# A hybrid decoder layer on eight cores: fewer experts cast ahead of time, and rings of other lengths

### Which function is being tuned?

```python
h = rmsnorm(x, g_mix)
proj = h @ w_in                                   # -> q | k | v | lru_x | lru_gate
attn = sliding_window_attention(rope(q), rope(k), v, sinks)    # 8 heads of 64, 2 kv heads, window 128
lx   = causal_depthwise_conv(lx, conv_w, conv_b)               # 4 taps, 512 channels
lru  = rg_lru(lx, ...) * gelu(lg)                              # recurrence along the tokens
x = x + concat(rmsnorm(attn), rmsnorm(lru)) @ w_out

h2 = rmsnorm(x, g_ffn)
# 4 groups of 8 experts: the best group, in it the 2 best experts of each token
x = x + sum over the 2 experts e of  w[e] * ((silu(h2 @ w_gate[e]) * (h2 @ w_up[e])) @ w_down[e])
                                                  # w_gate, w_up: 1024 x 512, w_down: 512 x 1024, float32
x = x + sigmoid(rmsnorm(x, g_ple) @ w_ple_gate) * (p @ w_ple_proj)
return rmsnorm(x, g_final)
```

### Which lines change?

Ten experts are cast instead of sixteen. The five casts behind blocks 1 to 3 are as many as before; behind the tiles of the own blocks there are now five, after tiles 0, 3, 5, 8 and 10, where before there was one after each of the tiles 0 to 10. Which experts have a cast copy changes from 0, 1, 2 and every odd one to 27 to the list in the diff. The ring `F10`, which holds the tiles of `x`, `h2` and its transpose, grows from 10 to 14 tiles of 1024 words; the rings `F5` and `H5`, for the recurrence and the attention, shrink.

```diff
-        F10 = R.pool(S, "f1024", 1024, 10)
+        F10 = R.pool(S, "f1024", 1024, 14)
         F64 = R.pool(S, "f640", 640, 3)
         H10 = R.pool(S, "b1024", 512, 7)
-        F5 = R.pool(S, "f512", 512, 14)
-        H5 = R.pool(S, "b512", 256, 22)
+        F5 = R.pool(S, "f512", 512, 12)
+        H5 = R.pool(S, "b512", 256, 14)
...
-        PC = sorted([0, 2] + [E for E in range(1, 28, 2)])
+        PC = [0, 1, 2, 6, 9, 13, 16, 20, 23, 27]
...
                     router_tile(gt - 16, xs[t], mt)
-                    if gt - 16 <= 10:
+                    if gt - 16 in (0, 3, 5, 8, 10):
                         precast(1, mt)
```

### What does the profiler show before the change?

The page is one execution under the profiler, slowest core; times in us unless marked ns, Lnnn a source line. Parts: engine busy times, 40 slices in busy tenths (PEclk is TensorE's granted clock), DMA queues, the critical chain, the costliest instruction groups (busy, mean ns, idle before and its releaser), DMA issues.

```text
span 1551.4 us, 24781 instructions; the slowest of 8 cores (1510.9 to 1551.4 us)
## 1 busy us (share of the span) xinstructions
PE 1103.8 (71%) x7772; PEld 716.7 (46%) x7772; DVE 733.3 (47%) x1283; ACT 727.7 (47%) x1376; POOL 491.0 (32%) x576
## 2 busy tenths in 40 slices
PE   2456389724972598870597999988989896852882
PEld 1123145413541354450475776766767674530341
DVE  4899877534752388437421222211212221116983
ACT  4888977625662488620142333332333332313652
POOL 3231132311221133130333433433434353111673
PEclk9767669856985598775698999999999998885986
DMA  9999995997699769935197898998788899568422
GB/s 224 217 142 136 110 106 89 139 135 102 84 136 136 107 90 132 167 129 189 29 237 180 214 219 208 220 241 226 185 227 200 224 162 167 148 214 306 163 109 110
DMA packets 74560, 254.32 MB, mean 164 GB/s; under 512 B 23735, under 2 KB 30647, under 8 KB 56000
## 3 DMA queue, kind: packets, MB, share of 16 engines
q0 software_dynamic: 43984, 134.60, 56.7%
q1 hardware_dynamic: 30448, 118.13, 23.0%
HBM read 434.85 MB, written 120.59 MB: 358 GB/s over the span
## 4 chain that ended last, share of the span: by engine, by line
PE 36%; DMA 26%; issue 12%; DVE 11%; ACT 6%; POOL 4%; another core or an unknown queue 4%; SPq 1%; DVEq 0%; ACTq 0%; POOLq 0%
PE ps L1377 14%; DMA sb_R<-h2scr,sb_R 7%; DMA sb_R<-xin 7%; PE ps L1349 7%; DMA xscr<-sb_R 3%; DMA sb_R<-w_pp 3%; PE ps L966 3%; DMA h2scr<-sb_R 2%; PE ps L1332 2%; PE ps L750 2%; DMA sb_R<-yscr 1%; DVE sb_R L1483 1%; POOL sb_R L1524 1%; PE ps L1003 1%
## 5 line engine op out<-in xcount | busy, mean ns | idle before, releaser
L1377 PE MATMUL ps<-sb_R 128*128 128x256 bf16 x3008 | 347.6, 277 | 6.2 <-DMA sb_R<-wall,sb_R 4.7
L1377 PEld LDWEIGHTS ps<-sb_R 128*128 128x128 bf16 x3008 | 298.7, 99 | 56.2 <-issue 7.1
L1382 DVE TENSOR_TENSOR sb_R<-sb_R,ps 128x512 bf16<-128x512 f32 x94 | 64.6, 688 | 317.7 <-PE ps L1377 269.1
L1359 POOL DMA_INDIRECT yscr<-sb_R x94 | 94.6, 1007 | 337.7 <-DVE sb_R L1356 296.8
L1349 PE MATMUL ps<-sb_R 128*128 128x512 bf16 x752 | 178.2, 390 | 0.8
L1381 ACT ACTIVATE sb_R<-ps 128x512 f32<-128x512 f32 x94 | 56.1, 597 | 258.1 <-PE ps L1377 209.5
L1335 ACT COPY sb_R<-ps 128x1024 bf16<-128x1024 bf16 x94 | 95.2, 1012 | 133.7 <-PE ps L1332 130.0
L1356 DVE COPY sb_R<-ps 128x512 f32<-128x512 f32 x94 | 64.9, 691 | 175.6 <-ACT sb_R L1354 89.7
L1303 POOL DMA_INDIRECT sb_R<-h2scr,sb_R x94 | 97.4, 1036 | 91.0 <-DVE sb_R L1262 62.2
L1349 PEld LDWEIGHTS ps<-sb_R 128*128 128x128 bf16 x752 | 73.0, 100 | 85.7 <-issue 13.9
L840 PE MATMUL ps<-sb_R 128*128 128x512 bf16 x128 | 36.3, 434 | 72.9 <-ACT sb_R L996 71.0
(11 more groups left out here) (248 smaller groups left out, 2098.1 us busy)
## 6 DMA issues: line engine op xcount, KB each, us to landing
wbf<-wall POOLq DMA_DIRECT2D x48, 1024.0 KB, 52.8
sb_R<-wbf SPq DMA_DIRECT2D x48, 1024.0 KB, 13.9
sb_R<-wall POOLq DMA_DIRECT2D x48, 1024.0 KB, 17.0
sb_R<-xin SPq DMA_DIRECT2D x32, 512.0 KB, 24.4
sb_R<-yscr SPq DMA_DIRECT2D x16, 1024.0 KB, 6.4
xscr<-sb_R SPq DMA_DIRECT2D x16, 512.0 KB, 25.0
sb_R<-xscr SPq DMA_DIRECT2D x16, 512.0 KB, 14.0
out<-sb_R SPq DMA_DIRECT2D x16, 512.0 KB, 2.7
```

The lines of the kernel that those rows point to most:

```text
L1359: return e.indirect_dma_start(y_d, bass.IndirectOffsetOnAxis(ap=didx[:, blk:blk + 1], axis=0), y.ap, None, bounds_check=breg(e, 2 * T_OWN ...
L1377: ins = e.matmul(pv[:, q * N:(q + 1) * N], lhsT=w_[:, c, f * P:(f + 1) * P], rhs=hT_[:, c, 0:N], start=(c == 0), stop=(c == 7))
```

### What were the times without the change?

| what | before |
|---|---|
| time, median of 3 runs | 1550.75 us (1549.37 to 1552.88) |
| the profiled execution's own time | 1552.96 us |
| span of the slowest core in it (core 0) | 1551.4 us (cores: 1510.9 to 1551.4) |
| busy, core 0: TensorE / VectorE / ScalarE / GpSimd | 71% / 47% / 47% / 32% |
| mean granted TensorE clock, core 0 | 0.822 of full speed |
| transfers of GpSimd's queue (software_dynamic) | 134.60 MB, 56.7% of 16 DMA engines' span |
| transfers of the other queues (hardware_dynamic) | 118.13 MB, 23.0% |
| cast transfers `wbf<-wall` | 48 of 1024 KB, median 52.8 us from issue to landing |

### Faster or slower?

The edit saved 5.3% of the run time.

The changed kernel takes 1469.09 us (median; 1466.21 to 1483.52) against 1551.82 us, a ratio of 0.9473 (95% interval 0.941 to 0.9535): 83 us faster. The execution in the profile took 1483.52 us, the longest of the four, with a span of 1481.9 us on core 0, the slowest of 8. Some executions, of the kernel before too, are longer by some per cent, with the cores of one die behind the others; times and ranges are those of the other executions, and where a profile shows such a one (the kernel with the experts loaded as before) only cores 4 to 7 of it are read.

A forecast was written before the change was run, and what follows sets the result against it. The prediction took transfers, not an engine, to hold up the own tokens' mixing stage; 1550.75 - 110 us of stalls + 36 us lost in the expert stage gave 1477 us, range 1420 to 1535 us.

The forecast's parts named there:

- Both terms of the sum: Mixing stage of the own tokens wins about 110 us of stalls; expert stage loses 36 us.
- 110 us of 143 us of waits: Own tokens' mixing stage: of 143 us in which the next block cannot begin, about 110 us go.
- 157 us of engine time: Own tokens' mixing stage: estimated transfer time of the six removed casts of 3 MB, at 8.7 us per MB.
- two pairs of pieces in the chain of waits: Mixing stage: unknown queue, then load of x, twice: 26.69 and 43.76 us, 26.68 and 45.87 us.
- The longer ring: Mixing stage: four more 1024-column tiles free next block's loads of x from waiting for stores; no size of its own.
- the smaller rings cost overlap: Recurrence and the attention before it: 14 instead of 22 tiles of 256 words lose some overlap; no separate size.
- The strongest way to the other side: Recurrence and attention serialise, only 40 us won; expert stage, software-queue bound, loses 70 us: 1581 us; slower 0.09.
- 36 us forecast: Expert stage: six experts as float32 on the software queue, 2.0 us times 18 MB, all counted lost.

The follow-up runs named there:

- the casts alone: Kernel before with only the casts changed (ten experts, five behind own tiles 0, 3, 5, 8, 10), old rings: 1501.44 us, ratio 0.9655.

### Why was the prediction right?

The forecast was 1477 us, faster, with a range of 1420 to 1535 us; the kernel takes 1469 us. Both terms of the sum were close: the first with its mechanism right as far as it went, the second by luck.

**The main cause: cast transfers out of the own tokens' stage.** The prediction said that the casts of expert weights fill the DMA engines while the mixing stage waits for transfers, and that 110 us of 143 us of waits would go; how much would go was a judgement and not worked out. The mixing stage became 117 us shorter (690.5 to 573.2 us to the last router product). When the transfers of six casts were cut to an eighth and all rings and the order of instructions left as they were, that stage became 96 us shorter, and the kernel took 1466 us with the expert stage unchanged. So those transfers alone account for 96 us, without the rings or a new order. By their rate in the kernel before (8.7 us per MB) the six casts had been put at 157 us of engine time; the software queue became 184 us shorter (491 to 307 us).

**How it comes about was read in part.** The prediction saw two pairs of pieces in the chain of waits, an unknown queue and then a long load of `x`, and said that these loads wait for tiles that are still being stored. They did: the unknown pieces are SyncE's queue, which stood 53.4 us in two waits for stores of `x` before it could start these loads. What the prediction did not see is a second link beside it: ScalarE's copy of transposed rows for the router (L996) stood 96 us for the slot of another tile that was still being stored. Both have one cause, the slow store: 512 KB took 25.0 us at the median among the casts; with the transfers cut it takes 3.3 us, and 2.6 and 7.2 us are left of the two waits; in the changed kernel it takes 3.7. The Trainium skill, page "DMA: Bandwidth & Descriptors", section "Issuing engines are not separate DMA queues", says that transfers interleave on the same 16 engines whichever engine starts them; the trace agrees, as stores of `x` on SyncE's queue landed over seven times faster when only casts on GpSimd's queue were cut.

**The longer ring was credited with too much by itself.** The prediction had the ring of 14 tiles let the loads run ahead. They do (the last load starts at 406.0 instead of 481.7 us), but alone, with sixteen casts kept, the new rings win only 14 us (1540 beside 1554 us in the same session): the wait left L996 (96 us) and came up as 85 us at the copy of the transposed queries (L887), in the next ring, behind the store of `h2`. Together with fewer casts the four tiles are worth 28 us of stage (601.4 to 573.2 us) and as much of the time by the ratios (0.9651 to 0.9473).

**That the smaller rings cost overlap was not seen.** With ten casts and the 1024-word ring at 10, the smaller rings gave 0.9651 of the time before and the old ones 0.9655; the stages differ by 4 us. With that ring at 14 the old lengths were not tried. The strongest way to the other side that the prediction named, the recurrence and the attention made serial by them, did not come.

**The expert stage paid 44 us, for 36 us forecast, but the sum behind the 36 us was off.** The prediction took 2 us for each of 18 MB that change queues and counted all as lost. The queues show 79 us more of transfer time: the software queue went from 380 to 504 us for 18.9 MB more, 6.5 us per MB, not 5.0. About 35 of the 79 us are hidden and 44 are lost; two errors met near the right number, which is luck. That the loads are the cause is shown: with ten casts and new rings, but sixteen experts again loaded as bfloat16 on the hardware queue, the stage fell from 655 to 607 us on cores 4 to 7 (608 before), and the ratio from 0.947 to 0.920. TensorE loses the time in waits for gathers, 28.5 us before and 63.8 after on core 0, as the prediction expected of loads that share the gathers' queue. Whether the gathers are held up by the queue or by the fuller engines (92% busy instead of 85.5%) no run tells apart.

**The spacing had no price in the prediction.** With the five casts behind tiles 1 to 5 in place of 0, 3, 5, 8 and 10 the kernel took 0.973 of the time before and not 0.9473, some 40 us more; the last router product came 35 us later. How much of this is the transfers and how much the order of work that the scheduler made for it was not separated.

### What carries over to other kernels?

Work that is moved ahead into "idle" transfer time has a price there: look for stores and loads that land many times later than with less of that work (25.0 against 3.3 us here), and for an engine or a queue that stands for the slot of a tile still being stored. A longer ring alone then mostly hands the wait to the next ring (14 us won here); thin out and space the background transfers first, and lengthen the ring after. The number of casts is a trade between two stages, here 93 us won against 42 us lost by the casts alone, so cut both at fixed lines and read them apart; whether ten is the best number was not tried.

### What did the runs show of the hardware that was not expected?

Transfers on one queue slow the stores of another many times over: `h2` stores of 256 KB took 31.8 us at the median among sixteen casts, 9.6 us with six of them cut to an eighth (both on core 0). In three stretches of the mixing stage before (300 to 360, 420 to 480 and 480 to 540 us, core 0) the DMA engines were 1.00, 0.99 and 0.90 busy, while the core moved 135, 136 and 124 GB/s. That rate counts the bytes that land, and a cast reads two for each that it writes; so the busy share, not the rate in GB/s, shows that the transfers were at their limit. Whether the limit is in the engines or in the memory behind them was not separated.

Two prices, as estimates from the growth of a queue's time and bytes: a float32 load with a cast adds about 6.5 us of the 16 engines for each MB in the expert stage (380 to 504 us for 18.9 MB), and a cast from memory to memory about 9.7 us for each MB in the mixing stage (307 to 491 us for 18.9 MB; 8.7 us is the mean of that queue before).
